# Two instead of one of eight modulation chunks on TensorE, the input's low part one chunk later, and the rotary keys turned behind attention's first unit

## The edit

VectorE sums six chunks of a quarter and TensorE two (`ADA_V`). VectorE computes the input's scaled quarter after two chunks of the next quarter instead of three, then takes one more chunk, and only then the low part of the input and of the two weight tiles. The rotary key's transpose stands behind attention's first unit in TensorE's program, and the waits for `b_free`, `cn_split` and `kpe_read` stand ahead of the third unit in the first pass. For that, TensorE's loop over the four passes is written out.

```diff
--- before.py
+++ after.py
@@ -81,7 +81,7 @@
 ADA1, ADA_MLA, ADA_SSD, ADA_ALL = 8, 4, 8, 16
 
 
-QUARTERS, ADA_V, ADA_BUFS = 4, 7, 5
+QUARTERS, ADA_V, ADA_BUFS = 4, 6, 5
 
 
 def constants():
@@ -750,15 +750,15 @@
                         last = nc.tensor.transpose(aux[:, b, 64 * k:64 * k + 64], dk[:, k, b * P:b * P + P],
                                                    ident[0:64, 0:64])
                     last.then_inc(dk_turned, 1)
+            def turn_kpe():
                 pe.wait_ge(kpe_ready, 1)
                 for b in range(BLK):
                     last = nc.tensor.transpose(aux[:, 3, b * P:b * P + P],
                                                kpe2[:, b, :, :].rearrange("p a b -> p (a b)"), ident)
                 last.then_inc(kpe_turned, 1)
+
             if on("att"):
-                pe.wait_ge(cn_split, 2)
-                pe.wait_ge(kpe_read, 1)
-                with pe.Fori(0, 4) as i:
+                for i in range(4):
                     for k in range(2):
                         if k == 1:
 
@@ -766,7 +766,7 @@
 
                         channel_unit(U_ATT, k, i, N_ATT, cqT_hi, cqT_lo, 0, RC - 1,
                                      [(ps[:, 1, k, e * SEQ:e * SEQ + SEQ], e * QH, e == 0) for e in range(2)], used=False)
-                        if k == 0:
+                        if k == 0 and i:
 
                             pe.wait_ge(b_free, i + 1)
 
@@ -781,6 +781,13 @@
                                 mm(o, cqT_lo[:, kc, t], rope[0][:, kc], start=False, stop=False)
                                 last = mm(o, cqT_hi[:, kc, t], rope[1][:, kc], start=False, stop=(kc == RC - 1))
                         last.then_inc(pe_used, 1)
+                        if (i, k) == (0, 0):
+                            turn_kpe()
+                    if i == 0:
+
+                        pe.wait_ge(b_free, 1)
+                        pe.wait_ge(cn_split, 2)
+                        pe.wait_ge(kpe_read, 1)
                     for k in range(2):
 
                         channel_unit(U_ATT, 2 + k, i, N_ATT, ckT_hi, ckT_lo, 0, RC - 1,
@@ -1553,6 +1560,8 @@
                     last = V.tensor_scalar(xnT[:, k, :], xnT[:, k, :], adacol[:, DC + k:DC + k + 1],
                                            adacol[:, k:k + 1], ALU.mult, ALU.add)
                     S.step(last) if k % 4 < 3 else last.then_inc(h_full, 1)
+
+            def h_low(q):
                 dve.wait_ge(h_hi_ready, q + 1)
                 V.tensor_tensor(h_lo[:, 4 * q:4 * q + 4, :], xnT[:, 4 * q:4 * q + 4, :],
                                 h_hi[:, 4 * q:4 * q + 4, :].bitcast(F32), ALU.subtract).then_inc(h_ready, 1)
@@ -1569,10 +1578,13 @@
             for b in range(BLK):
                 normalise(x_in[:, b, :], x_in[:, b, :], b + 1).then_inc(x_normed, 1)
             for q in range(1, QUARTERS):
-                ada1_chunks(q, 0, 3)
+                ada1_chunks(q, 0, 2)
                 h_quarter(q - 1)
+                ada1_chunks(q, 2, 3)
+                h_low(q - 1)
                 ada1_chunks(q, 3, ADA_V)
             h_quarter(QUARTERS - 1)
+            h_low(QUARTERS - 1)
 
             V.memset(kpeT[64:P, 0, :], 0.0).then_inc(kpe_zero, 1)
             V.memset(kpeT[0:64, 1, :], 0.0).then_inc(kpe_zero, 1)
```

## What the kernel has to compute

```python
ada = jnp.dot(jax.nn.silu(c), w_ada) + b_ada          # c: 2048, w_ada: 2048 x 12288
shift1, scale1, gate1, shift2, scale2, gate2 = jnp.split(ada[:, None, :], 6, axis=-1)
h = layer_norm(x) * (1 + scale1) + shift1
z, xbc, dt_raw, q_a, kv_a, k_r, g_logits = jnp.split(jnp.dot(h, w_in), IN_OFFSETS, axis=-1)
q = jnp.dot(rms_norm(q_a, q_norm_w), w_uq)            # 16 heads of 128 + 64 (rotary)
kv = jnp.dot(rms_norm(kv_a, kv_norm_w), w_ukv)        # 16 heads of 128 + 128
k_pe = apply_rope(k_r, cos, sin)                      # one rotary key for all heads
...                                                   # attention, SSD branch, gates, projections
...                                                   # layer norm, then PEER: gathered expert rows
```

## Baseline

| | us |
|---|---|
| Time before, median of 3 launches | 2916.93 (2910.3 to 2918.87) |
| Profiled execution, time / span | 2912.79 / 2911.1 |
| Busy in the span: TensorE / VectorE | 2407.8 / 2123.8 |
| VectorE, start of the four `adacol` (L1547), one a quarter | 52.34, 81.64, 112.44, 138.37 |
| Chunk sum of VectorE (L1533), mean | 1.28 (two of them in a chunk) |
| TensorE, first product of the four quarters (L633) | 59.48, 88.77, 119.58, 145.50 |
| VectorE's second split of attention's weights (L1464) | 174.39 to 176.68 |
| VectorE's third, behind ScalarE's L1058, which waited for the first unit | 190.64 |

### Its profile

The page is one execution under the profiler, slowest core; times in us unless marked ns, Lnnn a source line. Parts: engine busy times, 40 slices in busy tenths (PEclk is TensorE's granted clock), DMA queues, the critical chain, the costliest instruction groups (busy, mean ns, idle before and its releaser), DMA issues.

```text
span 2911.1 us, 38817 instructions
## 1 busy us (share of the span) xinstructions
PE 2407.8 (83%) x14598; PEld 2031.0 (70%) x14598; DVE 2123.8 (73%) x2562; ACT 982.4 (34%) x1337; POOL 881.9 (30%) x725
## 2 busy tenths in 40 slices
PE   4589998999999999999869766665565679999990
PEld 3589998988888888999759765665565664444440
DVE  7766667788878785444565888888898796666568
ACT  1144442344444444433343222225767630000000
POOL 0000001122222220000100565665665715444343
PEclk9799999999999999999989887877777779999995
DMA  8755658756555564655544899998999929999995
GB/s 343 290 171 200 226 198 295 254 203 205 203 201 202 203 210 167 233 179 182 217 144 145 339 368 377 397 376 361 394 374 370 414 90 413 413 413 414 414 413 228
DMA packets 144961, 817.83 MB, mean 281 GB/s; under 512 B 16520, under 2 KB 21248, under 8 KB 70832
## 3 DMA queue, kind: packets, MB, share of 16 engines
q0 software_dynamic: 93200, 477.21, 42.1%
q1 hardware_dynamic: 49728, 336.05, 31.3%
q10 hardware_dynamic: 1888, 2.59, 0.2%
HBM read 811.55 MB, written 4.23 MB: 280 GB/s over the span
## 4 chain that ended last, share of the span: by engine, by line
PE 42%; DVE 21%; DMA 20%; issue 9%; POOL 4%; ACT 3%; ACTq 0%; DVEq 0%; POOLq 0%
DMA vrow<-in_p_vg,acc 11%; PE ps L653 10%; PE ps L655 9%; PE ps L654 9%; DMA rrow<-in_peer_u,acc 7%; DVE ps L2042 3%; DVE rrow L2013 3%; POOL rrow L2177 3%; DVE wlo L1464 2%; ACT whi L1058 2%; PE ps L633 2%; DVE acc L1513 2%; PE ps L634 2%; PE ps L635 2%; DVE oh L2055 1%
## 5 line engine op out<-in xcount | busy, mean ns | idle before, releaser
L1464 DVE TENSOR_TENSOR wlo<-raw,whi 128x2048 fp32r<-128x2048 f32 x216 | 506.8, 2348 | 374.5 <-ACT whi L1058 365.1
L1058 ACT ACTIVATE whi<-raw 128x2048 fp32r<-128x2048 f32 x216 | 412.7, 1913 | 704.6 <-PE ps L655 479.2
L2177 POOL DMA_INDIRECT rrow<-in_peer_u,acc x256 | 443.5, 1732 | 455.4 <-DVE acc L1961 202.8
L2013 DVE CUSTOM_DVE_ANT_0 rrow<-rrow,h 128x2048 f32<-128x2048 f32 x200 | 449.6, 2287 | 61.0 <-DMA rrow<-in_peer_u,acc 60.6
L653 PE MATMUL ps<-h_hi,whi 128*128 128x256 f32 (+1 forms) x1568 | 453.1, 289 | 5.1 <-DVE wlo L1464 3.9
L2042 DVE SCALAR_TENSOR_TENSOR ps<-vrow,acc,ps 128x1024 f32<-128x1024 f32 x254 | 327.1, 1288 | 164.4 <-DMA vrow<-in_p_vg,acc 143.5
L654 PE MATMUL ps<-h_lo,whi 128*128 128x256 f32 (+1 forms) x1568 | 443.4, 283 | 0.0
L655 PE MATMUL ps<-h_hi,wlo 128*128 128x256 f32 (+1 forms) x1568 | 443.4, 283 | 0.0
L2177 POOL DMA_INDIRECT vrow<-in_p_vg,acc x256 | 247.7, 968 | 321.7 <-DVE ps L2042 232.6
L653 PEld LDWEIGHTS ps<-h_hi,whi 128*128 128x128 f32 (+1 forms) x1568 | 299.0, 191 | 17.9 <-issue 9.3
L654 PEld LDWEIGHTS ps<-h_lo,whi 128*128 128x128 f32 (+1 forms) x1568 | 299.0, 191 | 4.0 <-issue 3.8
(11 more groups left out here) (336 smaller groups left out, 4430.1 us busy)
## 6 DMA issues: line engine op xcount, KB each, us to landing
raw<-in_p_in SPq DMA_DIRECT2D x104, 1024.0 KB, 4.9
ada_in<-in_p_ada POOLq DMA_DIRECT2D x128, 512.0 KB
vden<-in_p_vd SPq DMA_DIRECT2D x64, 1024.0 KB
ada_in<-in_p_ada SPq DMA_DIRECT2D x32, 1024.0 KB, 10.0
raw<-in_p_so SPq DMA_DIRECT2D x32, 1024.0 KB, 4.8
raw<-in_p_mo SPq DMA_DIRECT2D x16, 1024.0 KB, 6.9
raw<-in_p_bc SPq DMA_DIRECT2D x16, 1024.0 KB, 4.9
raw<-in_p_mix SPq DMA_DIRECT2D x16, 1024.0 KB, 4.8
```

The lines of the kernel that those rows point to most:

```text
L1058: F(whi[:, n % 2, :, 0:cols_], raw[:, n % 4, :, 0:cols_], ACT.Copy).then_inc(hi_ready, 1)
L1464: V.tensor_tensor(wlo[:, n % 2, :, 0:cols_], raw[:, n % 4, :, 0:cols_], whi[:, n % 2, :, 0:cols_].bitcast(F32), ALU.subtract).then_inc(lo_ ...
L2013: last = V.tensor_tensor_reduce(row, row, h2[:, b, :], 1.0, 0.0, ALU.mult, ALU.add, dots[:, k, e:e + 1])
L2177: return G.indirect_dma_start(out=dst, out_offset=None, in_=table, in_offset=bass.IndirectOffsetOnAxis(ap=eid_all[:, r:r + 1], axis=0))
```

## Forecast, written ahead of the run

VectorE and TensorE taking turns bound the first 190 us, and shifts there pass to the end. Modulation +5.5 us and rotary keys -7.2 us gave -1.7 us; 2914.0 us was taken, as a load wait may shrink, range 2905 to 2922.

## Timing with the edit

Change in run time: +0.69%.

The changed kernel took 2934.78 us (median of 5, 2931.47 to 2936.13), the kernel before 2913.12 us (median of 5, 2910.3 to 2918.87). The ratio is 1.0069, with a 95% interval of 1.0055 to 1.0082: slower by 21.7 us, outside the range of 2905 to 2922 us.

The account below looks back on a forecast made before the run.

Parts of the forecast that it names:

- TensorE's path would set every quarter: First modulation: with the second chunk some 30 us a quarter, now TensorE's in each; about 4 us more in the last.
- A second chunk would add 3.5 to 3.6 us, and the sums behind it would stay at 1.8 us: First modulation, last period: TensorE's second chunk adds 3.5 to 3.6 us to 25.9 us, which held 1.8 us of sums.
- First quarter's first product 2 to 3 us later, as VectorE had slack: First quarter: second chunk costs 6.8 us ahead of the input's transposes; VectorE's 4 to 7 us slack leaves 2 to 3.
- The low part one chunk later would cost 0.8 us: First modulation: VectorE's chunk ahead of the low parts lengthens the 7.1 us to the next product to about 7.9.
- Rotary keys, -7.2 us: Attention's start: first unit begins at about 173.2 instead of 180.43, key turned behind it, second unit covers the copy; -7.2 us.
- What is shifted passes to the end: Whole kernel: shifts in the first 190 us pass to the end, since attention's passes follow TensorE without a gap.
- The strongest way to the other side: First quarter's delay in full (6.8 us), only 3 us of attention's gain left: 2926 us; slower by over 0.3% given 0.07.
- a late third split: Attention: the third unit's split being late would leave only 3 us of attention's gain; part of the 2926 us case.
- a gain of 1 us in the wide products: First modulation: shorter idle time ahead of the products may give back 1 us by an earlier clock.

## Afterwards

### Why the prediction was wrong

The main cause of the measured outcome is the second chunk of each quarter on TensorE. With one chunk on TensorE again and the rest of the change kept, the kernel took 2903.17 us (ratio 0.9966, 0.9953 to 0.9979, to the kernel before), where the changed kernel took 2934.78 us (ratio 1.0069, 1.0055 to 1.0082): 30 us between them. From 2.1 to 4.4 us into the chunks of quarters two to four the one-column products ran at half the pace that had been assumed, on the path that sets the quarter. Times of single products below are those of the profile's rows, two to a product of the program.

- **TensorE's path would set every quarter: right.** VectorE's scaling waited 9.0, 6.2 and 15.7 us for TensorE's sums in quarters two to four. With the second chunk's products left out altogether and VectorE still relieved of a chunk, the kernel took 2904.98 us (ratio 0.9980), no less than with seven chunks on VectorE (2903.17 us, 0.9966). So the times show no gain of the relief to set against the cost; VectorE waited 4.8 and 5.2 us for loads there, and 2.2 and 3.6 us with seven chunks.
- **A second chunk would add 3.5 to 3.6 us, and the sums behind it would stay at 1.8 us: this is the step that failed.** The two chunks took 11.5, 9.6 and 9.4 us in quarters two to four instead of 7.1, and the sums 3.4 us each. That is 9.2 + 4.9 = 14.1 us more than forecast, of 16.5 us by which the fourth quarter's first product came later (167.5 us of the span instead of 151.0). The price of one chunk was taken at the high clock, though the first quarter's was taken at 6.8 us, as its row before had it. The trace shows the granted clock go from 1.00 to 0.50 at 80.2 us, 2.1 us into the chunks, with TensorE busy throughout, and a row of one-column products go from 0.10 to 0.20 us. The warning stood in the rows of the kernel before: its sums, the same kind of product right behind the chunk, took 2.53 us at a clock of 0.73 in one quarter and 1.93 us in another.
- **The low clock cost little before and much after.** Before, TensorE was idle for 10.6 and 12.0 us ahead of quarters two and three, at 0.50, and waited for VectorE anyway. After, the same low clock lay under two chunks and the sums, which all stand on the path. The Trainium skill, page "TensorE: Matmul & The Clock Gate", section "What's actually happening", says that a gate sets the clock by how busy TensorE has been recently, with half and full rate as its two states. The two levels agree with the trace (0.50 and 1.00); being busy in the profile's sense was not enough to keep the high one, as 9.52 us of 9.52 were busy at 0.50.
- **Another order of the same work would not have saved it.** With the two chunks apart, one behind each unit of products, the kernel took 2930.02 us (ratio 1.0056, 1.0038 to 1.0073). Chunks and sums took 10 us less, and the wide products 7 us more, since the clock fell around the first chunk too.
- **First quarter's first product 2 to 3 us later, as VectorE had slack: too small.** It was 5.1 us. The second chunk cost 6.8 us there as forecast, and VectorE's slack held: its scaling began 2.8 us later (55.53 instead of 52.74 us). But ScalarE, which copies the transposes before it rounds the input and the weights, had no such slack: its rounding of the input began 5.1 us later (59.23 instead of 54.15), and the product followed that.
- **The low part one chunk later would cost 0.8 us: right, but it was priced as a cost alone.** From adacol to the first product it took 7.9 us, before 7.1. The same edit lets VectorE scale the input after two chunks instead of three. With one chunk on TensorE and the keys late, the kernel with this order took 2903.17 us and the one with the old order 2909.87 us, so it is worth some 7 us there. In the changed kernel VectorE waited for TensorE's sums, and the earlier scaling could not show.
- **Rotary keys, -7.2 us: the mechanism right, the size a little large.** Moved alone they gained 6.7 us up to the end of attention (271.8 us instead of 278.5), in the changed kernel 4.8 us. Little of the gain reached the end: the kernel with the keys moved alone took 2909.87 us, ratio 0.9992 (0.9979 to 1.0004). Its profiled execution, the slowest of ten, came 3.8 us later to the fourth quarter, mostly by a fall of the clock within that quarter's chunk, and lost 3.1 us in the SSD stage.
- **What is shifted passes to the end: nearly.** In the traces the changed kernel was 17.2 us late at the end of attention, lost 2.7 us more up to the end of the SSD stage and 2.7 us behind it. The first of these came in every kernel that turned the keys late (2.5 to 3.7 us), leaving out the one with added products. The written-out loop is not its cause: alone it took 2911.27 us, ratio 0.9999 (0.9988 to 1.0011). Neither cause was shown, so 5.4 of the 22.6 us between the two traces are not explained.
- **The strongest way to the other side was named with the wrong lever.** It took the first quarter's delay in full (6.8 us; it was 5.1) and a late third split (TensorE waited 1.0 us for it), and 2926 us. A low clock under the one-column products of quarters two to four was not among the risks, so the range ended at 2922 us. The clock came up only as a gain of 1 us in the wide products, and there it was about right: the products of quarters one to three took 39.0 us instead of 39.9.

### What to carry to other kernels

Before narrow products are moved onto TensorE, look up the granted clock of the stretch where they will stand, not only the duration of the few that are there now: a second dose can run at half the pace of the first, and take what stands behind it along. Price the relief of the other engine by what the next wait allows; here TensorE's sums and the loads took all that the times could show. A low clock under idle time is free, and work put there pays for it.

### What the runs showed of the hardware that was not expected

- The granted clock fell while TensorE was busy without a gap, with one-column products: it was 1.00 for 2.1, 4.1 and 4.4 us of the three stretches in the changed kernel, then 0.50 (stretches begun at 78.06, 113.72 and 147.55 us).
- A 128x512 product behind every four rows of one-column products did not hold the clock. In the second quarter it fell after 5.1 us, and the quarter's chunks and sums took 20.4 us instead of 15.1.
- Narrow products can be paid for later: with the two chunks apart, the unit of wide products behind a single chunk of 4.08 us ran at a granted clock of 0.67 on average and took 8.19 us, where the second unit of a quarter took 5.4 us at the high clock in the changed kernel (72.62 to 78.06 us).
- The fall does not come at a fixed place of the program. With the same products in the last quarter, chunk and sums took 5.3 us in the kernel before, 5.8 us with a loop behind them written out and 8.0 us with the keys turned late.
- The granted clock reads 1.00 from 35 to 50 us in the changed kernel, and yet the first 64 one-column products took 13.44 us, 0.21 us each, as long as at 0.50 later. At the start of this kernel the clock column does not tell the pace of these products; why is not shown.
